# Mixing product of three chunks as a stream of split weights, with float32 products kept for the last chunk

## The diff under test

The mixing product of chunks 0 to 2 is made of the same three parts as a projection. w_out is split in eight tiles of 1 MB (during the projections of chunk 1), stored to DRAM behind the split w_in, and streamed through the ring, which grows from three to five buffers. For each weight tile PE serves all four token tiles, in four banks; a half of the columns is done after four weight tiles. ACT makes the high half of y and POOL the low half. The last chunk keeps float32 products, in a new order of its inputs. Beside that, ACT makes the first tap of both convolutions, the inverse deviation of the long one is worked out on 128x4 elements and spread by a product with a diagonal matrix, and the row statistics of four token tiles are taken together.

```diff
-RING = 3
+RING = 5
+AHEAD = 3
+NM = KD
+PAIRS = ((6, 7), (0, 1), (2, 3), (4, 5))
+Y_ORDER = (6, 7, 0, 1, 2, 3, 4, 5)
...
-TAPS_EARLY = (0, 3, 10, 20)
-TAPS_MIX = (None, (4, 5, 7, 8, 10, 11, 12, 13), (10, 11, 12, 14, 15, 16, 17, 18), (21, 23, 25, 27, 29, 31, 31, 31))
+TAPS_FILL = (None, (0, 4), (0, 4), (3, 6))
+TAPS_EARLY = (0, 8, 9, 18)
+TAPS_TURN = (2, 2, 2, 0, 2, 2, 1, 0)
+TAPS_LAST = 26
 SPLIT = (NC - 1) * TPC
 ROUTED = (slice(0, SPLIT), slice(SPLIT, NT))
-MEAN_AT = (None, 7, 6, 4)
-VAR_AT = (None, 10, 8, 6)
-NORM_AT = (None, 9, 6)
+MEAN_AT = (None, 7, 6, 5)
+VAR_AT = (None, 9, 8, 7)
+SPREAD_AT = (None, 11, 10, 9)
+NORM_AT = (None, 7, 6)
+ROUTE_AT = 3
...
-    split_dram = nc.dram_tensor("w_in_split", [NZ, P, 2 * KD * P], F32).ap()
+    split_dram = nc.dram_tensor("weight_split", [NZ + NM, P, 2 * KD * P], F32).ap()
...
+    def mix_bank(c, i):
+        last_z = (c + 2) * NZ - 1
+        return ((last_z + 1) % 2, last_z % 2, 3, 4)[i]
 
...
             def channel_variance(c):
                 pe.wait_ge(S["squares"], (c + 1) * TA)
-                for t in range(TA):
-                    last = T.matmul(psum[VAR][:], onesd[:], sq[:, t, :], start=(t == 0), stop=(t == TA - 1))
+                for i in range(TPC):
+                    for t in range(TA):
+                        last = T.matmul(psum[VAR][:, i:i + 1], sq[:, t, i * P:(i + 1) * P], onesd[:, 0:1], start=(t == 0), stop=(t == TA - 1))
                 last.then_inc(S["var_ready"], 1)
 
-            def pool_maps(c):
+            def spread_rstd(c):
+                pe.wait_ge(S["diag_done"], (c + 1) * TPC)
+                T.matmul(psum[VAR][:], ones1[:], diag, start=True, stop=True).then_inc(S["spread"], 1)
+
...
+            def mix_tile(c, r):
+                g = ring_at(c + 1, NZ + r)
+                s, half, q = g % RING, r // 4, r % 4
+                pe.wait_ge(S[f"win_ld{s}"], 16 * ring_loads(g))
+                pe.wait_ge(S["y_low"], c * KD + 2 * (q + 1))
+                if r == 0:
+                    pe.wait_ge(S["b_norm"], (c + 1) * TA)
+                hi = wsp[s][:, 0].rearrange("p k n -> p (k n)")
+                lo = wsp[s][:, 1].rearrange("p k n -> p (k n)")
+                for i in range(TPC):
+                    if r == 0 and i < 2:
+                        pe.wait_ge(S["z_evac"], (c + 2) * NZ - 1 + i)
+                    if r == 4:
+                        pe.wait_ge(S["mix_taken"], c * TPC * 2 + i + 1)
+                    bank = psum[mix_bank(c, i)][:]
+                    for n, k in enumerate(PAIRS[q]):
+                        cols = slice(n * CHUNK, (n + 1) * CHUNK)
+                        y_hi, y_lo = yhi[:, k, i * P:(i + 1) * P], yT_lo[:, k, i * P:(i + 1) * P]
+                        T.matmul(bank, y_hi, hi[:, cols], start=(q == 0 and n == 0), stop=False)
+                        T.matmul(bank, y_hi, lo[:, cols], start=False, stop=False)
+                        last = T.matmul(bank, y_lo, hi[:, cols], start=False, stop=(q == 3 and n == 1))
+                    if q == 3:
+                        last.then_inc(S["mix_ready"], 1)
+                    elif i == TPC - 1:
+                        last.then_inc(S["mix_step"], 1)
+                    if i == 1 and c + 2 < NC and r >= 5:
+                        x_transposes(c + 2, ((4, 5, 7)[r - 5],))
+                if c + 2 < NC and (r < 4 or r == 6):
+                    x_transposes(c + 2, (r,))
+                if r in (4, 5):
+                    pool_map(c + 1, r - 4)
...
+            def mix_half(i, half):
+                c = NC - 1
+                    pe.wait_ge(S["wout_ld"], 16 * NM)
+                    pe.wait_ge(S["yc_done"], NC * TP)
+                    pe.wait_ge(S["b_norm"], NC * TA)
+                    pe.wait_ge(S["mix_taken"], c * TPC * 2)
+                elif i > 0:
+                    pe.wait_ge(S["mix_taken"], (c * TPC + i - 1) * 2 + half + 1)
+                for n, k in enumerate((6, 7, 3, 4, 5, 0, 1, 2)):
+                    if i == 0 and half == 0 and 3 <= k < 6:
+                        pe.wait_ge(S["y_done"], c * TA + k - 2)
+                    if i == 0 and half == 0 and k < 3:
+                        pe.wait_ge(S["conv_a_done"], c * TA + k + 1)
+                    q, at = K_TILE[k]
+                    last = T.matmul(bank[:], yT[:, k, i * P:(i + 1) * P], wout[:, 4 * half + q, at, :], start=(n == 0), stop=(n == KD - 1))
...
                     if m == MEAN_AT[c]:
                         channel_mean(c - 1)
                     if m == VAR_AT[c]:
                         channel_variance(c - 1)
-                pe.wait_ge(S["wout_ld"], 16)
-                for i in range(TPC):
-                    mix_half(c - 1, i, 0)
-                    if c + 1 < NC and i == TPC - 1:
-                        x_transposes(c + 1, (6, 7))
-                    mix_half(c - 1, i, 1)
-                    if c + 1 < NC and i < TPC - 1:
-                        x_transposes(c + 1, (2 * i, 2 * i + 1))
-                pool_maps(c)
+                    if m == SPREAD_AT[c]:
+                        spread_rstd(c - 1)
+                for r in range(NM):
+                    mix_tile(c - 1, r)
...
+            def first_tap_b(c):
+                act.wait_ge(S["products"], c * NPAIR + pair_number(c, "b", TA - 1) + 1)
+                act.wait_ge(S["halo_v"], c + 1)
+                wait(act, "conv_b_done", c * TA)
+                for t in range(TA):
+                    A.activation(psum[ACC + t][:], vbuf[:, t, 0:CHUNK], ACT.Identity, bias=par_col(CBB0 + t),
+                                 scale=par_col(CB0 + t * KB)).then_inc(S["tap0_b"], 1)
+
+            def first_tap_a(c):
+                act.wait_ge(S["products"], c * NPAIR + pair_number(c, "a", TA - 1) + 1)
+                act.wait_ge(S["halo_u"], c + 1)
+                if c == 0:
+                    for s in range(2):
+                        act.wait_ge(S[f"stage_st{s}"], 16 * NM // 2)
+                else:
+                    act.wait_ge(S["mix_ready"], c * TPC * 2)
+                for t in range(TA):
+                    A.activation(yT[:, t, :], ubuf[:, t, 0:CHUNK], ACT.Copy, scale=par_col(CA0 + t * KA)).then_inc(S["tap0_a"], 1)
+
+            def diagonal(c):
+                act.wait_ge(S["b_rstd"], c + 1)
+                for i in range(TPC):
+                    A.activation(diag[:, i * P:(i + 1) * P], ident, ACT.Copy, scale=bvar[:, 0, i:i + 1]).then_inc(S["diag_done"], 1)
+
+            def y_high(c, ready, ks):
+                for n, k in enumerate(ks):
+                    act.wait_ge(S[ready], c * TA + n + 1)
+                    A.activation(yhi[:, k, :], yT[:, k, :], ACT.Copy).then_inc(S["y_high"], 1)
+
...
-            def conv_a(c):
+            def conv_a_tap(c, j):
+                for t in range(TA):
+                    if j == 1:
+                        dve.wait_ge(S["tap0_a"], c * TA + t + 1)
+                    else:
+                        ch.until(ch.n - TA + 1)
+                    ch.open(V.scalar_tensor_tensor(yT[:, t, :], ubuf[:, t, j:j + CHUNK], par_col(CA0 + t * KA + j), yT[:, t, :], ALU.mult, ALU.add))
+
+            def conv_a_gate(c):
+                ch = a_ch
-                        if j == 0:
-                            ch.open(V.tensor_scalar(yT[:, t, :], src, w, None, ALU.mult))
+                    ch.until(ch.n - TA + 1 + t)
...
+            def conv_b_rstd(c):
+                dve.wait_ge(S["var_ready"], c + 1)
+                rsqrt(n_ch, bvar[:, 0, :], bvar[:, 1, :], bvar[:, 2, :], psum[VAR][:, 0:TPC], signal="b_rstd")
+
             def conv_b_norm(c):
+                dve.wait_ge(S["spread"], c + 1)
+                for t in range(TA):
+                    dve.wait_ge(S["centred"], c * TA + t + 1)
+                    V.tensor_tensor(cb[:, t, :], cb[:, t, :], psum[VAR][:], ALU.mult).then_inc(S["b_norm"], 1)
+
+            def conv_b_gate(c):
                 ch = n_ch
-                dve.wait_ge(S["var_ready"], c + 1)
-                rsqrt(ch, rs[:, 0, 0:CHUNK], rs[:, 1, 0:CHUNK], psum[VAR][:], psum[VAR][:])
-                dve.wait_ge(S["centred"], (c + 1) * TA)
-                for t in range(TA):
-                    V.tensor_tensor(cb[:, t, :], cb[:, t, :], rs[:, 0, 0:CHUNK], ALU.mult).then_inc(S["b_norm"], 1)
                 for t in range(TA):
...
             def mix_take(c, i, half):
+                bank = MIX + half if c == NC - 1 else mix_bank(c, i)
-                mix_ch.open(V.bn_stats(bst[:, 12 + 6 * half:18 + 6 * half], r))
-            def mix_stats(c, i):
+                V.scalar_tensor_tensor(r, r, ALPHA, psum[bank][:], ALU.mult, ALU.add).then_inc(S["mix_taken"], 1)
+
+            def half_stats(c, i, half):
+                at = 12 + 12 * i + 6 * half
+                mix_ch.open(V.bn_stats(bst[:, at:at + 6], res[:, i, half * 512:(half + 1) * 512]))
+
+            def mix_stats(c, i, n):
+                for j in range(i, i + n):
+                    ch.open(V.bn_aggr(mv[:, 1, j, :], bst[:, 12 + 12 * j:24 + 12 * j]))
```

(206 more changed lines are left out.)

232 lines of the change are left out of this document (144 added, 88 removed).

## The program it belongs to

```python
def hybrid_mixer(h, w_in, ...):
    z = h @ w_in                                   # 2048x1024 by 1024x2176
    a_gate_b, a_gate_c, a_val, b_val, b_gate, p_in = jnp.split(z, cuts, axis=-1)
    y_a = a_gate_b * causal_depthwise_conv(a_gate_c * a_val, conv_a_w)      # 3 taps
    v = b_val * jax.nn.sigmoid(b_gate)
    v = causal_depthwise_conv(v, conv_b_w) + conv_b_b                       # 31 taps
    y_b = jax.nn.silu(layer_norm(v, ln_conv_g, ln_conv_b))
    y_c = multiscale_pool(p_in, pool_w, pool_scale)
    return jnp.concatenate([y_a, y_b, y_c], axis=-1) @ w_out                # 1024x1024

h = layer_norm(x, ln_in_g, ln_in_b)
h = layer_norm(ALPHA * h + hybrid_mixer(h, ...), ln_mix_g, ln_mix_b)
h = layer_norm(ALPHA * h + grouped_moe(h, ...), ln_ffn_g, ln_ffn_b)         # 32 experts, top 2
```

## Where the time went without the edit

| | |
|---|---|
| time, median of 3 runs | 1747.59 us (1747.16 to 1747.64) |
| the profiled execution: its time, its span | 1749.46 us, 1747.6 us |
| PE busy | 1546.4 us, 88% of the span |
| DVE busy | 1239.4 us, 71% |
| ACT busy | 762.3 us, 44% |
| POOL busy | 654.8 us, 37% |
| granted TensorE clock, mean | 0.947 |

### Profiler output for the unedited kernel

One profiled execution on the slowest core, in us unless ns is written; L12 is line 12 of the kernel. 1 busy time (PEld: TensorE's weight loads), 2 busy tenths in 40 slices (PEclk: granted clock), 3 DMA queues, 4 the chain that ended last, 5 costly groups with the idle time before them and its releaser, 6 DMA issues.

```text
span 1747.6 us, 22596 instructions
## 1 busy us (share of the span) xinstructions
PE 1546.4 (88%) x6600; PEld 1171.4 (67%) x6601; DVE 1239.4 (71%) x1838; ACT 762.3 (44%) x832; POOL 654.8 (37%) x439
## 2 busy tenths in 40 slices
PE   3998999999999987925999999999999999998920
PEld 3777765885588553424878778777878878777720
DVE  4799587998768987462659656587354486588858
ACT  3321211220211021133668666687355577687723
POOL 3560312131300131553537444463334355463315
PEclk9999999999999998857999999999999999999965
DMA  7977551853075321135789957799656687799964
GB/s 279 376 286 300 207 181 48 268 191 143 26 251 205 145 97 48 49 128 162 253 287 343 353 192 233 255 367 373 212 192 203 205 293 266 265 368 378 346 245 180
DMA packets 132522, 401.87 MB, mean 230 GB/s; under 512 B 9584, under 2 KB 11120, under 8 KB 123632
## 3 DMA queue, kind: packets, MB, share of 16 engines
q1 hardware_dynamic: 110544, 324.20, 50.2%
q0 software_dynamic: 14992, 51.45, 11.9%
q10 hardware_dynamic: 6944, 25.69, 3.7%
HBM read 323.13 MB, written 78.71 MB: 230 GB/s over the span
## 4 chain that ended last, share of the span: by engine, by line
PE 71%; DVE 11%; DMA 10%; issue 4%; POOL 2%; ACT 1%; ACTq 0%; DVEq 0%; SPq 0%; POOLq 0%
PE bank L560 12%; PE bank L666 7%; PE bank L664 7%; PE bank L665 7%; PE bank L524 6%; PE bank L526 6%; PE bank L525 6%; PE bank L701 4%; PE bank L702 4%; PE bank L706 4%; DMA piece<-in_w_gate 3%; DMA piece<-in_w_down 2%; DVE w_lo L1281 2%; PE bank L591 2%; PE bank L688 1%
## 5 line engine op out<-in xcount | busy, mean ns | idle before, releaser
L1281 DVE TENSOR_TENSOR w_lo<-piece,w_hi 128x2048 fp32r<-128x2048 f32 x192 | 426.1, 2283 | 1.9 <-ACT w_hi L897 1.5
L897 ACT ACTIVATE w_hi<-piece 128x2048 fp32r<-128x2048 f32 x192 | 361.6, 1911 | 25.4 <-DMA piece<-in_w_down 14.1
L664 PE MATMUL bank<-w_hi,xT_hi 128*128 128x512 f32 x736 | 287.3, 390 | 1.8 <-DVE xT_lo L1285 1.8
L666 PE MATMUL bank<-w_hi,xT_lo 128*128 128x512 f32 x736 | 287.4, 390 | 0.0
L665 PE MATMUL bank<-w_lo,xT_hi 128*128 128x512 f32 x736 | 287.0, 390 | 0.0
L560 PE MATMUL bank<-wout,yT 128*128 128x512 f32 x512 | 229.0, 607 | 3.8 <-DVE res L1106 3.8
L1028 DVE SCALAR_TENSOR_TENSOR bank<-vbuf,par,bank 128x512 f32<-128x512 f32 x348 | 231.6, 747 | 0.1
L524 PE MATMUL bank<-hT_hi,wsp 128*128 128x512 f32 x544 | 217.1, 399 | 5.7 <-DMA wsp<-w_in_split 4.1
L526 PE MATMUL bank<-hT_hi,wsp 128*128 128x512 f32 x544 | 212.8, 391 | 0.0
L525 PE MATMUL bank<-hT_lo,wsp 128*128 128x512 f32 x544 | 212.3, 390 | 0.0
L560 PEld LDWEIGHTS bank<-wout,yT 128*128 128x128 f32 x512 | 98.9, 195 | 124.6 <-issue 119.1
(11 more groups left out here) (186 smaller groups left out, 2164.9 us busy)
## 6 DMA issues: line engine op xcount, KB each, us to landing
piece<-in_w_gate SPq DMA_DIRECT2D x64, 1024.0 KB, 8.1
piece<-in_w_up SPq DMA_DIRECT2D x64, 1024.0 KB, 11.2
piece<-in_w_down SPq DMA_DIRECT2D x64, 1024.0 KB, 13.1
wsp<-w_in_split SPq DMA_DIRECT2D x51, 1024.0 KB, 5.9
w_in_split<-wsp SPq DMA_DIRECT2D x17, 1024.0 KB, 5.5
res<-in_w_in SPq DMA_DIRECT2D x17, 512.0 KB, 8.3
xin<-in_x SPq DMA_DIRECT2D x16, 512.0 KB, 6.3
h_scratch<-xin ACTq DMA_DIRECT2D x16, 512.0 KB, 6.7
```

The lines of the kernel that those rows point to most:

```text
L664: T.matmul(bank, lhs_hi, rhs_hi, start=start, stop=False)
L666: return T.matmul(bank, lhs_lo, rhs_hi, start=False, stop=stop)
L897: A.activation(w_hi[p][:], piece[p][:], ACT.Copy).then_inc(S["w_hi_done"], 1)
L1281: V.tensor_tensor(w_lo[p][:], piece[p][:], w_hi[p][:].bitcast(F32), ALU.subtract).then_inc(S["w_lo_done"], 1)
```

## Forecast, written ahead of the run

The prediction took TensorE (PE) to set the pace in the mixer, DVE close behind. Its sum was 1747.6 - 32 + 9 - 12 + 5 = 1718 us, put at 1714 us with part of the seams hidden, range 1698 to 1730.

## Measured

New time over old: 1.0203, so slower.

The changed kernel takes 1782.25 us (median of 4 runs, 1778.03 to 1793.42) against 1747.38 us before: 2.0% slower, a ratio of 1.0203 with a 95% interval of 1.0183 to 1.0223. The forecast was 1714 us, faster.

The account below looks back on a forecast made before the run.

Parts of the forecast that it names:

- PE sets the pace in the mixing stages: Mixing products between two projections: the chain of waits stays on PE without a gap, DVE close behind (49.39 of 50 us).
- a float32 product of 0.86 us becomes three of 0.23 us: Mixing product of four token tiles: 64 float32 products (54.93 us) become 64 x 3 split ones of 0.23 us, 44.2 us.
- 32 us were forecast for three chunks: Mixing products of three chunks: 10.7 us less for each, 32 us in all, all on the path.
- new waits where a mixing product meets the next projection: Seams around the mixing products: 3 us added a chunk, 9 us in all, together with the spread of about 1 us.
- DVE loses work too, so it should keep up: Mixer: first taps to ACT, a narrow inverse root and fewer small steps let DVE keep up with PE; no size given.
- The step for the end of the mixer: End of mixer, PE waiting for DVE: 12 us gain from narrow steps, first tap on ACT, earlier last product; 5 us lost.
- 5 us of row statistics: End of the mixer: row statistics that now fall there cost about 5 us, set against the 12 us of gain.
- The alternative named beforehand: Every chunk: DVE or GpSimd becomes the limit, PE idles some 20 us at each seam, near 1755 us; slower given 0.03.

## Afterwards

### Why the prediction was wrong

The main cause, outright: the split products save what they should, about 31 us in three stages, and three things that the change brought with them cost more. A serial staging of the split w_out ahead of the first mixing product costs 21 us (with a plain copy of w_out in its place the kernel took 1761.21 us, against 1782.25 us). One tap moved into ACT's queue too far back costs 17 us (with this tap back on DVE the kernel took 1765.56 us). And the row work and routing of chunk 2, pushed out of the mixing product into the part where nothing overlaps, lengthen that part by 21 us in the profiles; forced on the kernel before alone, they cost it 30 us (1777.53 us against 1747.05 us), though that run changed the order of the last part with the rows and doesn't divide the two. Nine more us lie in the projections between the mixing products.

- That PE sets the pace in the mixing stages, and that a float32 product of 0.86 us becomes three of 0.23 us, was right. 32 us were forecast for three chunks; the stages with their transposes and pool maps went from 60.2, 60.2 and 56.7 us to 50.0, 50.0 and 46.4 us, 30.7 us less. The Trainium skill, in "FP8 and Floating Point Precision", section "TensorE Precision Notes", says that a true float32 product takes four passes through the array. The trace agrees roughly: 0.86 us is 3.7 times 0.23 us. Three of 0.23 us are 0.69 us, so a fifth of the product is all that the split form can save here.
- That new waits where a mixing product meets the next projection, with the spread of the inverse deviation, would cost 9 us was right in size and by luck. The stretches of projections grew by 2.5 and 6.6 us, but PE waited at none of these seams. The first 2.5 us are the spread (0.94 us) and nine products at a granted clock of about half (0.43 us each in place of 0.23 us, some 1.6 us), just behind a variance product that the change turned into 24 products of one column. The other 6.6 us hold the same, 2.05 us in which PE idles for the spread, and a second fall of the clock behind that. The forecast had the spread and neither of the other two. All of this was read from the trace, not tried alone.
- The first step that failed is one that the prediction left out altogether: it counted the products and never asked where the split of w_out is made, so its sum has no term for it. The split of w_out goes through two buffers, and one of them is the output buffer of the short convolution. Eight tiles in two buffers, 14 us a round, of which 10 us is the store, make about 57 us in series, and the first tap of that convolution stands behind the last store. With the loop gone and the same bytes written, the stretch up to the first mixing product was 107.7 us, as good as the 107.9 us of before, against 131.9 us with the loop.
- The step "DVE loses work too, so it should keep up" was right in the mean and wrong where it mattered. DVE's share of the stretch behind the first mixing product fell from 96% to 84%. But a tap given to ACT is available when ACT's program comes to it. In chunk 0 it stood behind the copy of projection tile 7, DVE sat idle for 15.3 us in place of 5.5 us, and DVE was the limit of that chunk: the turned chunk 1 came 13.8 us later and PE waited.
- The step for the end of the mixer had the wrong sign: 7 us of gain forecast, 21 us of loss found. The narrow inverse root did come (nine steps of about 0.16 us in place of 0.71 us). PE did start its last mixing product sooner, 27.4 us after the third stage in place of 31.1 us, and then spent 90.7 us on it in place of 70.7 us. What was counted as 5 us of row statistics was the head of a long chain: statistics, norm on ACT, two affine steps of 2.4 us on POOL for each token tile, transposes, logits, and all of the routing behind them. Tile by tile that chain ran beneath the mixing product; with four token tiles served at once all rows are complete only at its end.
- The alternative named beforehand, PE idling 20 us at every seam and some 1755 us in all because DVE or POOL is the limit, isn't what happened. The kernel is slower still, but the losses are two single delays ahead of the first mixing product and one behind the third.

With w_out copied and the tap back on DVE the kernel takes 1749.04 us, the time of before within the measurement. The 31 us that the products save are then spent on the stretches of projections (10.7 us more than before) and on the last part (23.2 us more). Whether a kernel that hands over chunk 2 tile by tile, with everything else as in the change, would keep them wasn't tried.

### What to carry to other kernels

When a faster form of an operation needs prepared operands, follow the preparation as a chain of its own: tiles times (compute + store) divided by buffers, and who waits for the buffers afterwards. An operation moved to an idle engine starts when that engine's program reaches it, so its place in the order matters more than its length. And an order that completes many results at once, in place of one after the other, moves whatever hangs on them behind the stage; ahead of a part where little overlaps, that lengthens the kernel (here by 21 to 30 us).

### What the runs showed of the hardware

DVE's steps in the last part grew when POOL's affine steps fell beside them. The gate of the long convolution, L1269, takes 0.55 us as a median; in the kernel after, its last three took 7.46 us, back to back with POOL at work. From the timeline of the kernel after, DVE:

```profile
677.21 7.53 DVE L1269 TENSOR_SCALAR cb<-cb,par 128x512 f32<-128x512 f32 x3
```

And POOL at the same time:

```profile
676.70 2.80 POOL L1605 TENSOR_TENSOR res<-res,rowp 128x1024 f32<-128x1024 f32 x1
679.57 2.40 POOL L1607 TENSOR_TENSOR res<-res,rowp 128x1024 f32<-128x1024 f32 x1
681.93 2.52 POOL L1605 TENSOR_TENSOR res<-res,rowp 128x1024 f32<-128x1024 f32 x1
```

Each DVE step lasts about as long as one POOL step. The six steps of the short convolution, 0.74 us each as a median, tell the same: they took 8.18 us in the last part of the kernel before, where two of POOL's affine steps ran beside them, and 12.33 us in the same kernel with the rows of chunk 2 late. The Trainium skill, in "SBUF — State Buffer", section "SBUF: two separate sides", says that DVE and GpSimd share a pair of ports, which some forms of a DVE instruction take under an exclusive lock for the whole instruction. The durations here (2.5 us for a step of 0.55 us) agree with that. So the late rows seem to cost twice: once as work in the last part, and once by slowing the DVE work that they fell beside.
